# Two layers of a hybrid decoder trunk: second group's gate/up products behind the first's, the next pair gathered later, first refills in halves, sums opened on four row strips

## The chip, the cores and the metric

The kernel runs on one core of a Trainium2 chip, in one launch. The metric is device time in microseconds. TensorE multiplies, VectorE, ScalarE and GpSimd compute on vectors, and SyncE's queue issues every DMA.

## The reference, cut to what matters

Two layers, each a mixer (pooling, a recurrence, attention) and then a mixture of experts. The change lies in the mixture:

```
x = x + moe(rms_norm(x))          # 256 tokens, width 1024
logits = t @ router_w + router_b  # 32 experts, the top 4 of each token, softmax over the four
gu  = xb @ w_gate_up[e] + b_gate_up[e]      # 1024 -> 2*256, for the tokens of expert e
act = (up + 1) * gate * sigmoid(1.702 * gate)        # clamped
y   = act @ w_down[e] + b_down[e]           # 256 -> 1024
out = sum over the token's four experts of gates * y
```

Everything is float32. An expert's weights are 2 MB (gate/up) and 1 MB (down), read once per layer: 32 experts, 96 MB a layer.

## The kernel before, in words

**Tiling.** The experts stand in 14 groups of 128 token slots. A group has 1, 2 or 4 experts with 128, 64 or 32 slots each (WIDTHS): groups 0 to 3 have two experts each, experts 0 and 1, 2 and 3, and so on. Two groups make a batch (a pair), whose tokens are gathered together. From the seventh expert on, the order of the experts is sorted at run time by how many tokens they have; their numbers are read from `ids`. Tokens beyond an expert's slots go into overflow jobs, done in a tail behind group 13; in this data layer 0 has no job and layer 1 has one.

**A group's turn on TensorE** (`group_turn`, written out by hand, line 769): gate/up products of group n into bank 0 (`gate_up`, L678 the bias product that opens them, L689 the products, eight k-steps), `turn` of group n-1 (L701, L703: transposes of its activations and of its gates by slot), one `gather` chunk of the next pair (L662, products with the selection matrix; a pair takes four chunks of two k-tiles), `down` of group n-1 (L717), another gather chunk, and `combine` of group n-1 (L729: its outputs added to the four sums in banks 4 to 7). A float32 product is two passes. The experts of one group stand on separate column strips of the array. Gathers go through bank 3; VectorE (`tiles_out`, L1200) copies the odd chunks out and ScalarE (L1542) the even ones, into the token buffer of the pair (two buffers).

Group 0's turn has no group before it. It is: its gate/up products (with `ranks_by_place` between), `open_sums` (L764), the first two gather chunks of the pair of groups 2 and 3; group 1's turn has the other two. `open_sums` starts the four sums with gates^T x down biases, four products of K = 32 (the experts), with 128 tokens by 512 columns each.

**The gates.** VectorE builds the gates [128 tokens, 2, 32] (L1160); TensorE transposes them (`turn_gates`, L650) into bank 7 behind the first gather chunk, and VectorE copies 32 partitions of it to `gT`.

**VectorE at a group's products**: clamps gate and up out of bank 0 (L1255, L1256, which frees the bank), builds the owners of the next group (L1191, a condition of its bias product), then the activation (L1260, L1263) and the rest of the down outputs (L1275).

**SyncE's queue.** Six slots hold weights. Experts 0 to 5 are loaded before the stage; expert j's gate/up goes into the slot of j-6 when that one's group has done its gate/up products (`gu_ps`), and its down weights when that group's down products are done. All loads are issued in one written order: group by group, first gate/up, then down (lines 391 to 402). The down biases are loaded ahead, into the part of the token buffer that the pair of groups 2 and 3 will fill (line 387).

Of the kernel before, what the change touches and what calls it, by code (L numbers as in the profile page):

```python
# [85 lines left out]


def sorted_place(j):


    if j < FIXED:
        return j
    places = sorted(range(FIXED, E), key=lambda i: (-group_of[i].w, i))
    return FIXED + places.index(j)


def build(nc, x_in, small_a, small_b, w_in, w_out, experts, b_gate_up, b_down, consts, consts_b, out):
    with ExitStack() as ctx:
# [3 lines left out]
        def counter(name, per, base=0):  # L102
            return Counter(ctx.enter_context(nc.semaphore(name)), per, base)
# [34 lines left out]
        units = sb("units", 4 * FF)  # L138
        bdn = tokens[:, 2 * D:3 * D]
        g, u, th, act_e = (units[:, FF * n:FF * n + FF] for n in range(4))  # L140
# [46 lines left out]
        lgT = pflat[:, 0:SEQ]  # L187
        gT = pflat[:, SEQ:2 * SEQ]
        hot = pflat[:, 2 * SEQ:2 * SEQ + TT * TOPK * E].rearrange("p (t k e) -> p t k e", t=TT, k=TOPK)
        pairs = pflat[:, 3 * SEQ:3 * SEQ + TT * 2 * E].rearrange("p (t k e) -> p t k e", t=TT, k=2)  # L190
# [8 lines left out]
        by_expert = gl[:, :, :].rearrange("p a (b e) -> p (a b) e", e=E)  # L199
        gates, halfg, rank = (by_expert[:, TT * n:TT * n + TT, :] for n in range(3))  # L200

# [40 lines left out]
        loads = [sum(slot_of(j) == n for j in range(E)) for n in range(RING)]  # L242
        up_in = [counter(f"gate_up_slot{n}_landed", 16 * loads[n]) for n in range(RING)]
        down_in = [counter(f"down_slot{n}_landed", 16 * loads[n]) for n in range(RING)]
# [38 lines left out]
        gth_ps = counter("tokens_gathered", 4 * BATCHES)  # L283
        xT_dve, xT_act = counter("xT_by_dve", 2 * BATCHES), counter("xT_by_act", 2 * BATCHES)
        gu_ps, gu_rd = counter("gate_up_product", GROUPS), counter("gate_up_read", GROUPS, base=1)
        sg_ok, am_ok, act_ok = counter("tanh_done", GROUPS), counter("swiglu_half", GROUPS), counter("swiglu_done", GROUPS, base=1)
# [46 lines left out]
        def _(sp_):  # L333
# [4 lines left out]
            for l in range(DEPTH):  # L338
# [28 lines left out]
                def load_up(j):  # L367
                    sp_.dma_start(up_w[slot_of(j)], one(experts, l * E + expert(j))[:, 0:GU]).then_inc(up_in[slot_of(j)].sem, 16)

                def load_down(j):  # L370
                    sp_.dma_start(down_w[slot_of(j)], one(experts, l * E + expert(j))[:, GU:SLOT]).then_inc(down_in[slot_of(j)].sem, 16)
# [14 lines left out]
                sp_.wait_ge(*wo_ps.at(l, 12))  # L386
                sp_.dma_start(bdn[0:E, :], one(b_down, l)).then_inc(bdn_in.sem, 16)
                sp_.wait_ge(*lgT_ps.at(l, 1))
# [3 lines left out]
                for g in range(GROUPS):  # L392
                    free_up = [j for j in range(RING, E) if group_of[j - RING].n == g]
                    free_down = [j for j in range(RING, E) if group_of[j - RING].n == g - 1]
                    if free_up:
                        sp_.wait_ge(*gu_ps.at(l, g + 1))
                    for j in free_up:
                        load_up(j)
                    if free_down:
                        sp_.wait_ge(*dn_ps.at(l, 2 * g))  # L400
                    for j in free_down:
                        load_down(j)
# [24 lines left out]
        def _(pe):  # L427
# [5 lines left out]
            for l in range(DEPTH):  # L433
# [233 lines left out]
                def gate_up(p, first):  # L667

                    pe.wait_ge(*pick_ok.at(l, p.n + 1))
                    pe.wait_ge(*gu_rd.at(l, p.n))  # L670
                    if first:
                        pe.wait_ge(*xT_act.at(l, 1))
                    elif p.first:
                        pe.wait_ge(*xT_dve.at(l, 2 * p.batch + 2))
                        pe.wait_ge(*xT_act.at(l, 2 * p.batch + 2))
                    for j in p.members:
                        pe.wait_ge(*up_in[slot_of(j)].at(l, 16 * (load_of(j) + 1)))
                    pe.matmul(bank[0][:, :], pick[0:3 * E, :], b_rows[0:3 * E, :], start=True, stop=False,  # L678
                              skip_group_check=True)
                    for k in range(KD):  # L680
                        if first and k in (2, 6):
                            pe.wait_ge(*xT_dve.at(l, k // 4 + 1))
                        if first and k == 4:
                            pe.wait_ge(*xT_act.at(l, 2))
                        if first and k == 5:
# [72 lines left out]
                def open_sums():  # L758

                    pe.wait_ge(*sort_ok.at(l, SORT_STEPS))  # L760
                    pe.wait_ge(*bdn_in.at(l, 16))
                    for t in range(TT):
                        for h in range(2):
                            pe.matmul(bank[4 + 2 * t + h][:, :], gT[0:E, t * P:t * P + P], bdn[0:E, h * 512:h * 512 + 512],  # L764
                                      start=True, stop=False, skip_group_check=True)

                def group_turn(p, before, more=True, job=None):

                    gate_up(p, not before)
                    if before:  # L770
                        turn(before)
                    else:
                        open_sums()
                    unit = 0 if p.first else 2
# [102 lines left out]
        def _(dve):  # L877
# [11 lines left out]
            for l in range(DEPTH):  # L889
# [258 lines left out]
                def gate_steps():  # L1148
# [13 lines left out]
                    step(dve.tensor_scalar(halfg[:, :, :], gates[:, :, :], 0.5, None, ALU.mult))  # L1162
                    assert rs[0] == ROUTER_STEPS
# [114 lines left out]
                def group_turn(p, before=None, choose=True, spread=True, more=True, another=True, job=None):  # L1278
# [3 lines left out]
                    if before:  # L1282
                        down_rest(before)
                    if more:
                        tiles_out(p.batch + 1, 1 - p.par, 1 if p.first else 3)
# [138 lines left out]
        def _(act):  # L1424
# [3 lines left out]
            for l in range(DEPTH):  # L1428
# [144 lines left out]
                def group_turn(p, before, more=True, job=None):  # L1573
                    if before:
                        turned_out(before)
                    tanh(p)
                    if job is not None:
                        job_tiles_out(0, job)
                    if more:
                        tiles_out(p.batch + 1, 1 - p.par, 0 if p.first else 2)  # L1580
                    if before:
                        down_out(before)
                group_turn(group[0], None)
                for n in range(1, GROUPS - 2):
# [213 lines left out]
```

## Time and profile before

Three timed runs: 771.67 us median (770.66 to 773.6). The profiled execution:

| | |
|---|---|
| its own time | 765.02 us |
| its span | 763.2 us |
| granted TensorE clock, mean | 0.976 |
| busy: TensorE, VectorE, ScalarE | 708.0, 312.1, 173.7 us |
| DMA | 237.89 MB, mean 312 GB/s |
| expert stage of layer 0 and layer 1, first gate/up product | at 148.1 and 516.8 us |

Busy time of TensorE is modelled at its ends and overlaps; time on the path is read from starts. "Issue" as releaser means that the profile shows nothing that the engine waited for.

### The profile page before, as it was taken

How to read it: one execution, taken by the hardware profiler on the slowest of the kernel's cores; microseconds unless marked ns; L12 is line 12 of the kernel's file. 1: busy time of each engine (PE TensorE's matmuls, PEld its weight loads, DVE VectorE, ACT ScalarE, POOL GpSimd, SP SyncE). 2: the span in 40 equal slices, each digit the busy share in tenths (PEclk: the TensorE clock that was granted, in tenths of full speed). 3: DMA queues.
4: the chain of work that ended last, by engine and by line, in shares of the span. 5: the costliest groups of instructions: out<-in, count | busy, mean ns of one | idle time of the engine just before them, and what ended most of it. 6: DMA issues, size and time to landing. Idle time of an engine off the chain costs nothing.

```text
span 763.2 us, 9628 instructions
## 1 busy us (share of the span) xinstructions
PE 708.0 (93%) x3433; PEld 365.3 (48%) x3433; DVE 312.1 (41%) x809; ACT 173.7 (23%) x423; POOL 68.9 (9%) x90
## 2 busy tenths in 40 slices
PE   3999999899999999969699999979999999999985
PEld 2477544544445444433345845554444445444442
DVE  3067653544533332312433676364355323332223
ACT  2013333112112211211301144220122112211121
POOL 1045202000000000000002541300000000000000
PEclk9999999999999999989989999999999999999999
DMA  9970474169999999999993019514799999999941
GB/s 374 439 312 1 173 333 173 56 230 382 391 420 427 423 422 429 424 423 368 426 416 170 1 39 423 211 63 173 325 393 393 427 423 428 421 431 424 418 204 58
DMA packets 21399, 237.89 MB, mean 312 GB/s; under 512 B 2400, under 2 KB 2784, under 8 KB 3424
## 3 DMA queue, kind: packets, MB, share of 16 engines
q1 hardware_dynamic: 21344, 237.17, 75.1%
q8 instruction: 33, 0.54, 0.3%
q14 instruction: 22, 0.18, 0.1%
HBM read 236.11 MB, written 1.05 MB: 311 GB/s over the span
## 4 chain that ended last, share of the span: by engine, by line
PE 88%; DMA 4%; DVE 4%; issue 2%; ACT 1%; SPq 1%; DVEq 0%; POOL 0%; ACTq 0%; POOLq 0%
PE bank L689 25%; PE bank L717 13%; PE bank L662 8%; PE bank L475 8%; PE bank L570 7%; PE bank L729 6%; PE bank L483 5%; PE bank L497 4%; DMA ring<-experts 2%; DMA ring<-w_in 2%; PE bank L701 1%; PE bank L764 1%; PE bank L678 1%; PE bank L825 1%; PE bank L553 1%
## 5 line engine op out<-in xcount | busy, mean ns | idle before, releaser
L689 PE MATMUL bank<-ring,tokens 128*64 128x512 f32 (+2 forms) x672 | 185.7, 597 | 0.0
L1269 DVE TENSOR_SCALAR slot_home<-bank 128x256 fp32r<-128x256 f32 x28 | 11.9, 425 | 208.0 <-PE bank L703 208.0
L717 PE MATMUL bank<-ring,act_turned 128*64 128x512 f32 (+2 forms) x336 | 94.7, 597 | 1.4 <-ACT act_turned L1550 1.4
L689 PEld LDWEIGHTS bank<-ring,tokens 128*64 128x64 f32 (+2 forms) x672 | 58.5, 134 | 74.3 <-issue 74.2
L689 PE MATMUL bank<-slot,tokens 128*64 128x512 f32 (+1 forms) x192 | 85.3, 595 | 0.0
L1550 ACT COPY act_turned<-bank 128x256 f32<-128x256 f32 x28 | 10.4, 372 | 285.3 <-PE bank L703 285.3
L662 PE MATMUL bank<-selection,token_parts 128*128 128x256 f32 x448 | 70.1, 303 | 5.4 <-DVE selection L1171 3.6
L662 PEld LDWEIGHTS bank<-selection,token_parts 128*128 128x128 f32 x448 | 59.7, 200 | 24.8 <-issue 22.5
L689 PE MATMUL bank<-gate_up_slot,tokens 128*32 128x512 f32 (+1 forms) x160 | 70.6, 594 | 0.0
L475 PE MATMUL bank<-ring,hT 128*128 128x512 f32 x128 | 58.8, 622 | 4.9 <-DMA ring<-w_in 3.9
L570 PE MATMUL bank<-area,hT 128*128 128x512 f32 x128 | 59.8, 605 | 0.2
L1567 ACT ACTIVATE down_part<-bank,gcol 128x512 fp32r<-128x512 f32 x56 | 38.5, 687 | 46.0 <-PE bank L717 46.0
L729 PE MATMUL bank<-down_part,slot_home 128*128 128x512 f32 x112 | 44.5, 398 | 2.2 <-DVE down_rest_b L1275 2.2
L717 PEld LDWEIGHTS bank<-ring,act_turned 128*64 128x64 f32 (+2 forms) x336 | 27.7, 132 | 33.8 <-issue 30.1
L717 PE MATMUL bank<-slot,act_turned 128*64 128x512 f32 (+1 forms) x96 | 43.7, 597 | 0.0
L475 PEld LDWEIGHTS bank<-ring,hT 128*128 128x128 f32 x128 | 25.4, 200 | 37.4 <-issue 36.0
L483 PE MATMUL bank<-hT,ring 128*128 128x256 f32 x192 | 41.8, 379 | 0.0
L483 PEld LDWEIGHTS bank<-hT,ring 128*128 128x128 f32 x192 | 36.5, 190 | 5.8 <-issue 1.0
L717 PE MATMUL bank<-hT,act_turned 128*32 128x512 f32 (+1 forms) x80 | 36.3, 597 | 0.5 <-ACT act_turned L1550 0.5
L689 PEld LDWEIGHTS bank<-slot,tokens 128*64 128x64 f32 (+1 forms) x192 | 23.4, 128 | 24.3 <-issue 24.2
L570 PEld LDWEIGHTS bank<-area,hT 128*128 128x128 f32 x128 | 22.7, 190 | 24.4 <-issue 23.7
L1275 DVE SCALAR_TENSOR_TENSOR down_rest_a<-bank,gcol,down_part 128x512 fp32r<-128x512 f32 x28 | 21.0, 751 | 30.2 <-ACT down_part L1567 30.2
(292 smaller groups left out, 890.5 us busy)
## 6 DMA issues: line engine op xcount, KB each, us to landing
ring<-experts SPq DMA_DIRECT2D x43, 2048.0 KB, 16.0
ring<-experts SPq DMA_DIRECT2D x43, 1024.0 KB, 20.1
slot<-experts SPq DMA_DIRECT2D x12, 2048.0 KB, 14.4
gate_up_slot<-experts SPq DMA_DIRECT2D x10, 2048.0 KB, 16.6
ring<-w_in SPq DMA_DIRECT2D x6, 3072.0 KB, 13.9
slot<-experts SPq DMA_DIRECT2D x12, 1024.0 KB, 16.1
hT<-experts SPq DMA_DIRECT2D x10, 1024.0 KB, 15.2
area<-w_out SPq DMA_DIRECT2D x2, 4096.0 KB, 21.1
```

What stands on the lines that cost most here:

```text
L475: mm = pe.matmul(bank[4 + 2 * n + t][:, :], hT[:, k, t * P:t * P + P], win[:, k, 768 + 512 * n:1280 + 512 * n], start=(k == 0), stop=(k == ...
L483: mm = pe.matmul(bank[b][:, c * SEQ:c * SEQ + SEQ], win[:, k, c0 + c * P:c0 + c * P + P], hT[:, k, :], start=(k == 0), stop=(k == KD - 1))
L497: mm = pe.matmul(bank[3][:, :], hT[:, k, t * P:t * P + P], win[:, k, 1792:2304], start=(k == 0), stop=(k == KD - 1))
L570: mm = pe.matmul(bank[2 + n % 2][:, :], yT[:, k, t * P:t * P + P], wout[:, k, c * 512:c * 512 + 512], start=(k == k0), stop=(k == k1 - 1))
L662: mm = pe.matmul(bank[b][:, dt * SEQ:dt * SEQ + SEQ], xs2[:, n, t, k * P:k * P + P], sm[:, par or 0, t, :], start=(t == 0 and n == 0), sto ...
L689: mm = pe.matmul(bank[0][i * p.w:i * p.w + p.w, :], xT[:, p.par, k, c:c + p.w], up_w[slot_of(j)][:, k * 2 * FF:(k + 1) * 2 * FF], start=False,
L717: mm = pe.matmul(bank[1 + h][c:c + p.w, :], ag[:, k, c:c + p.w], down_w[slot_of(j)][:, k * D + h * 512:k * D + h * 512 + 512], start=(k == ...
L729: mm = pe.matmul(bank[4 + 2 * t + h][:, :], home[:, t * P:t * P + P], part, start=False, stop=False, skip_group_check=True)
L1269: dve.tensor_scalar(home[:, :], bank[2][:, 0:SEQ], 0.0, None, ALU.is_gt).then_inc(home_ok.sem, 1)
L1275: dve.scalar_tensor_tensor(y_lo[h][:, :], bank[1 + h][:, :], gcol[:, 0:1], y_hi[:, h * 512:h * 512 + 512], ALU.mult, ALU.subtract).then_in ...
L1550: act.copy(ag[:, :, :], bank[1][:, 0:SEQ].rearrange("p (n s) -> p n s", n=2)).then_inc(ag_ok.sem, 1)
L1567: act.activation(y_hi[:, h * 512:h * 512 + 512], bank[1 + h][:, :], ACT.Copy, scale=gcol[:, 0:1]).then_inc(y_rd.sem, 1)
```

## The change

- TensorE: `first_turns` replaces the turns of groups 0 and 1. Group 0's gate/up products, the opening of the sums, group 1's gate/up products, group 0's turn; then chunk 0 of the next pair, group 0's down, chunk 1, its combine, chunk 2, chunk 3 (into bank 1). The group of index 2 waits for its tokens step by step, as group 0 did.
- `open_sums`: product (t, h) has its operands on partitions 32(2t+h) to 32(2t+h)+31. For that the gates are written four times side by side, transposed 128 wide, and copied 128 partitions high; the down biases come from HBM as [128, 512] (halves by row strip, the pair repeated for both t) instead of [32, 1024].
- SyncE: gate/up of experts 6 to 9 is loaded in two halves, the first after k-step 4 of group 0 or 1 (`gu_half`), the second after all eight.
- VectorE and ScalarE: copies of the gather chunks in the new order.

```
+def up_pieces(j):
+    return 2 if RING <= j < RING + 4 else 1
+def up_mark(j):
+    return 16 * sum(up_pieces(i) for i in range(j + 1) if slot_of(i) == slot_of(j))
...
-        bdn = tokens[:, 2 * D:3 * D]
+        bdn = tokens[:, 2 * D:2 * D + D // 2]
...
+        gates_4 = pflat[:, 2 * SEQ:2 * SEQ + TT * 4 * E].rearrange("p (t s e) -> p t s e", t=TT, s=4)
...
+                def load_up_part(j, c):
+                    n = GU // 2
+                    sp_.dma_start(up_w[slot_of(j)][:, n * c:n * c + n], one(experts, l * E + expert(j))[:, n * c:n * c + n]
+                                  ).then_inc(up_in[slot_of(j)].sem, 16)
...
-                sp_.dma_start(bdn[0:E, :], one(b_down, l)).then_inc(bdn_in.sem, 16)
+                sp_.dma_start(bdn, one(b_down, l)).then_inc(bdn_in.sem, 16)
...
+                    in_parts = [j for j in free_up if up_pieces(j) == 2]
+                    if in_parts:
+                        sp_.wait_ge(*gu_half.at(l, g + 1))
+                    for j in in_parts:
+                        load_up_part(j, 0)
                     if free_up:
                         sp_.wait_ge(*gu_ps.at(l, g + 1))
                     for j in free_up:
-                        load_up(j)
+                        if j in in_parts:
+                            load_up_part(j, 1)
+                        else:
+                            load_up(j)
...
-                        mm = pe.transpose(bank[7][0:E, t * P:t * P + P], gates[:, t, :], ident)
+                        mm = pe.transpose(bank[7][:, t * P:t * P + P], gates_4[:, t, :, :].rearrange("p s e -> p (s e)"), ident)
...
+                    if b != 3 and par is not None:
+                        pe.wait_ge(*ylo_ok.at(l, 2))
...
+                    by_k = p.n in (0, 2)
...
+                        if by_k and k in (2, 6):
+                            pe.wait_ge(*xT_dve.at(l, 2 * p.batch + k // 4 + 1))
+                        if by_k and k == 4:
+                            pe.wait_ge(*xT_act.at(l, 2 * p.batch + 2))
...
+                        if p.n < 2 and k == KD // 2 - 1:
+                            mm.then_inc(gu_half.sem, 1)
...
-                            pe.matmul(bank[4 + 2 * t + h][:, :], gT[0:E, t * P:t * P + P], bdn[0:E, h * 512:h * 512 + 512],
+                            strip = slice(E * (2 * t + h), E * (2 * t + h) + E)
+                            pe.matmul(bank[4 + 2 * t + h][:, :], gT[strip, t * P:t * P + P], bdn[strip, :],
                                       start=True, stop=False, skip_group_check=True)
...
-                group_turn(group[0], None)
-                for n in range(1, GROUPS - 2):
+                def first_turns():
+                    gate_up(group[0])
+                    open_sums()
+                    gate_up(group[1])
+                    turn(group[0])
+                    pe.wait_ge(*sm_ok.at(l, 2))
+                    gather(1, 1, 0)
+                    down(group[0])
+                    gather(1, 1, 1)
+                    combine(group[0])
+                    gather(1, 1, 2)
+                    gather(1, 1, 3, b=1)
+                first_turns()
+                for n in range(2, GROUPS - 2):
                     group_turn(group[n], group[n - 1])
...
-                    step(dve.tensor_tensor(gates[:, :, :], pairs[:, :, 0, :], pairs[:, :, 1, :], ALU.add))
+                    step(dve.tensor_tensor(gates_4, pairs[:, :, 0, :].unsqueeze(2).broadcast_to([P, TT, 4, E]),
+                                           pairs[:, :, 1, :].unsqueeze(2).broadcast_to([P, TT, 4, E]), ALU.add))
...
-                dve.tensor_copy(gT[0:E, :], bank[7][0:E, 0:SEQ]).then_inc(gT_ok.sem, 1)
+                dve.tensor_copy(gT, bank[7][:, 0:SEQ]).then_inc(gT_ok.sem, 1)
...
# VectorE                                                  # ScalarE
+                    if p.n == 1:                          +    if more and p.n:
+                        tiles_out(1, 1, 1)                +        tiles_out(p.batch + 1, 1 - p.par, 0 if p.first or p.n == 1 else 2)
+                        tiles_out(1, 1, 3, 1)             +    if before: down_out(before)
+                    elif more and p.n:                    +    if p.n == 1:
+                        tiles_out(p.batch + 1, 1 - p.par, 1 if p.first else 3)   +        tiles_out(1, 1, 2)
```

## Rows read from the trace of the kernel before

**Rows 1.** The page: the chain that ended last, by engine.
```profile
PE 88%; DMA 4%; DVE 4%; issue 2%; ACT 1%; SPq 1%; DVEq 0%; POOL 0%; ACTq 0%; POOLq 0%
```

**Rows 2.** Chain in order of time (start us, us, what), start of both expert stages.
```profile
155.55 3.63 PE bank L764 x8
...
170.31 0.95 PE bank L662 x8
...
524.20 3.63 PE bank L764 x8
```

**Rows 3.** Timeline, TensorE (start, us, line, tiles, shapes, count, [idle before]), 155 to 178.
```profile
155.48 3.70 PE L764 MATMUL bank<-tokens,ps 32*128 32x512 f32 x8
159.10 1.22 PE L662 MATMUL bank<-selection,token_parts 128*128 128x256 f32 x8
161.25 1.22 PE L662 MATMUL bank<-selection,token_parts 128*128 128x256 f32 x8 [0.93 <-ACT tokens L1542]
162.31 0.39 PE L678 MATMUL bank<-pp 96*128 96x512 bf16 x1
177.65 0.39 PE L678 MATMUL bank<-pp 96*128 96x512 bf16 x1
```

**Rows 4.** Timeline, TensorE: two row strips; two of four column strips.
```profile
70.47 0.60 PE L514 MATMUL bank<-mixed 64*128 64x256 f32 x4
...
354.11 0.62 PE L689 MATMUL bank<-ring,tokens 128*32 128x512 f32 x1
354.13 0.62 PE L689 MATMUL bank<-ring,tokens 128*32 128x512 f32 x1
```

**Rows 5.** Timeline, VectorE, behind group 0's and in group 1's turn.
```profile
155.59 0.42 DVE L1255 TENSOR_SCALAR units<-bank 128x256 f32<-128x256 f32 x1 [0.95 <-PE bank L689]
156.27 0.27 DVE L1191 TENSOR_SCALAR pp<-cst 96x128 bf16<-96x128 f32 x1
176.27 0.87 DVE L1200 TENSOR_SCALAR tokens<-bank,pb 128x256 f32<-128x256 f32 x2
```

**Rows 6.** Timeline at the gates; then stretches (us, busy by engine, clock, DMA share, GB/s).
```profile
137.99 0.43 DVE L1140 TENSOR_TENSOR ps<-cst,tif 128x256 f32<-128x256 f32 x1
141.27 1.19 PE L662 MATMUL bank<-selection,token_parts 128*128 128x256 f32 x8 [1.79 <-DVE selection L1171]
142.22 0.23 DVE L1160 TENSOR_TENSOR gl<-ps 128x64 f32<-128x64 f32 x1
142.51 0.39 PE L650 MATMUL bank<-cst,gl 128*32 128x128 f32 x2
...
143.00:146.60 3.60, 3.60 (x20) 3.60 (x19) 2.10 (x8) 0.72 (x3) 0.00 (x0) 0.53 0.00 0
```

**Rows 7.** Stretches, as above, and SyncE's issues.
```profile
168.00:172.00 4.00, 4.00 (x25) 2.02 (x22) 1.31 (x5) 1.32 (x5) 0.00 (x0) 1.00 0.29 70
208.00:330.00 122.00, 122.00 (x673) 57.57 (x672) 43.15 (x101) 26.91 (x64) 0.00 (x0) 1.00 1.01 424
570.00:576.00 6.00, 6.00 (x34) 3.21 (x33) 3.67 (x9) 3.05 (x8) 0.00 (x0) 1.00 0.90 311
576.00:732.00 156.00, 153.68 (x856) 73.43 (x854) 53.13 (x127) 33.22 (x80) 0.00 (x0) 1.00 1.01 424
...
569.87 0.33 SPq L368 DMA_DIRECT2D slot<-experts  x1
570.97 0.33 SPq L368 DMA_DIRECT2D ring<-experts  x1
```

**Rows 8.** Waits of TensorE, 700 to 740, and timeline before group 12.
```profile
PE bank L823 <- DMA ring<-experts: 2.1, 1, 2.1
PE bank L678 <- DMA ring<-experts: 1.8, 1, 1.8
PE bank L678 <- issue: 0.5, 1, 0.5
...
337.76 0.59 PE L678 MATMUL bank<-pp 96*128 96x512 bf16 x1 [7.02 <-issue]
```

More of the change, by code:

```diff
@@ L199, in build @@
         by_expert = gl[:, :, :].rearrange("p a (b e) -> p (a b) e", e=E)
-        gates, halfg, rank = (by_expert[:, TT * n:TT * n + TT, :] for n in range(3))
+        halfg, rank = (by_expert[:, TT * n:TT * n + TT, :] for n in (1, 2))
         sel = by_expert[:, 8, :].bitcast(BF16).rearrange("p (t e) -> p t e", t=TT)
@@ L242, in build @@
         loads = [sum(slot_of(j) == n for j in range(E)) for n in range(RING)]
-        up_in = [counter(f"gate_up_slot{n}_landed", 16 * loads[n]) for n in range(RING)]
+        up_in = [counter(f"gate_up_slot{n}_landed", max(up_mark(j) for j in range(E) if slot_of(j) == n)) for n in range(RING)]
         down_in = [counter(f"down_slot{n}_landed", 16 * loads[n]) for n in range(RING)]
@@ L284, in build @@
         xT_dve, xT_act = counter("xT_by_dve", 2 * BATCHES), counter("xT_by_act", 2 * BATCHES)
+        gu_half = counter("gate_up_half_product", 2)
         gu_ps, gu_rd = counter("gate_up_product", GROUPS), counter("gate_up_read", GROUPS, base=1)
@@ L665, in gather, with gate_up @@
                     mm.then_inc(gth_ps.sem, 1)
-                def gate_up(p, first):
+                def gate_up(p):
+                    by_k = p.n in (0, 2)
                     pe.wait_ge(*pick_ok.at(l, p.n + 1))
                     pe.wait_ge(*gu_rd.at(l, p.n))
-                    if first:
-                        pe.wait_ge(*xT_act.at(l, 1))
+                    if by_k:
+                        pe.wait_ge(*xT_act.at(l, 2 * p.batch + 1))
                     elif p.first:
@@ L676, in gate_up @@
                     for j in p.members:
-                        pe.wait_ge(*up_in[slot_of(j)].at(l, 16 * (load_of(j) + 1)))
+                        pe.wait_ge(*up_in[slot_of(j)].at(l, up_mark(j)))
                     pe.matmul(bank[0][:, :], pick[0:3 * E, :], b_rows[0:3 * E, :], start=True, stop=False,
@@ L680, in gate_up @@
                     for k in range(KD):
[L681 to L685, printed above, removed]
+                        if by_k and k in (2, 6):
+                            pe.wait_ge(*xT_dve.at(l, 2 * p.batch + k // 4 + 1))
+                        if by_k and k == 4:
+                            pe.wait_ge(*xT_act.at(l, 2 * p.batch + 2))
+                        if p.n == 0 and k == 5:
                             ranks_by_place()
@@ L763, in open_sums @@
                         for h in range(2):
-                            pe.matmul(bank[4 + 2 * t + h][:, :], gT[0:E, t * P:t * P + P], bdn[0:E, h * 512:h * 512 + 512],
+                            strip = slice(E * (2 * t + h), E * (2 * t + h) + E)
+                            pe.matmul(bank[4 + 2 * t + h][:, :], gT[strip, t * P:t * P + P], bdn[strip, :],
                                       start=True, stop=False, skip_group_check=True)
                 def group_turn(p, before, more=True, job=None):
-                    gate_up(p, not before)
+                    gate_up(p)
                     if before:
                         turn(before)
-                    else:
-                        open_sums()
                     unit = 0 if p.first else 2
@@ L1159, in gate_steps @@
                     settle()
-                    step(dve.tensor_tensor(gates[:, :, :], pairs[:, :, 0, :], pairs[:, :, 1, :], ALU.add))
+                    step(dve.tensor_tensor(gates_4, pairs[:, :, 0, :].unsqueeze(2).broadcast_to([P, TT, 4, E]),
+                                           pairs[:, :, 1, :].unsqueeze(2).broadcast_to([P, TT, 4, E]), ALU.add))
                     settle()
-                    step(dve.tensor_scalar(halfg[:, :, :], gates[:, :, :], 0.5, None, ALU.mult))
+                    step(dve.tensor_scalar(halfg[:, :, :], gates_4[:, :, 0, :], 0.5, None, ALU.mult))
                     assert rs[0] == ROUTER_STEPS
@@ L1283, in group_turn @@
                         down_rest(before)
-                    if more:
+                    if p.n == 1:
+                        tiles_out(1, 1, 1)
+                        tiles_out(1, 1, 3, 1)
+                    elif more and p.n:
                         tiles_out(p.batch + 1, 1 - p.par, 1 if p.first else 3)
@@ L1578, in group_turn @@
                         job_tiles_out(0, job)
-                    if more:
-                        tiles_out(p.batch + 1, 1 - p.par, 0 if p.first else 2)
+                    if more and p.n:
+                        tiles_out(p.batch + 1, 1 - p.par, 0 if p.first or p.n == 1 else 2)
                     if before:
                         down_out(before)
+                    if p.n == 1:
+                        tiles_out(1, 1, 2)
                 group_turn(group[0], None)
@@ L1784 @@
     consts_b = np.concatenate([np.triu(np.ones((P, P)), 1), np.ones((P, P))], axis=1).astype(ml_dtypes.bfloat16)
+    halves = A(b_down).reshape(DEPTH, E, 2, D // 2).transpose(0, 2, 1, 3).reshape(DEPTH, 2 * E, D // 2)
+    b_down_rows = np.concatenate([halves] * TT, axis=1)
     arrays = {
@@ L1788 @@
         "w_out": w_out_p.reshape(DEPTH, P, -1), "experts": experts,
-        "b_gate_up": np.concatenate([A(b_gate_up)] * 3, axis=1), "b_down": A(b_down), "consts": consts, "consts_b": consts_b,
+        "b_gate_up": np.concatenate([A(b_gate_up)] * 3, axis=1), "b_down": b_down_rows, "consts": consts, "consts_b": consts_b,
     }
```

## The prediction

> **What bounds the kernel now.** I read the page's chain first, then the chain in order of time through the start of both expert stages, then the timeline around each step that the change touches, and last the waits and stretches of the DMA queue.
>
> TensorE carries 88% of the chain that ended last [rows 1]. From the first group on, the expert stage is one almost unbroken TensorE sequence in each layer, so a microsecond taken off TensorE there is one off the span, if weights arrive in time. At its start stand, behind the first group's products, the opening of the sums (3.63 us from 155.55) [rows 2] and two gathers with a pause between them; the timeline names that pause: 0.93 us for ScalarE's copy of tokens out of bank 3 [rows 3]. Layer 1 repeats it all 368.65 us later (524.20) [rows 2], so each step is priced once and counted twice.
>
> The weights are the second bound. In 208 to 330 the queue moves 424 GB/s with a share of 1.01, and again in 576 to 732; before that it has room (70 GB/s in 168 to 172, 311 in 570 to 576) [rows 7]. Near layer 1's end TensorE waits for weights, 1.8 us at group 13 and 2.1 us at the overflow job [rows 8]. A gain of TensorE in layer 1 is therefore real only if the stream of weights ends earlier by as much.
>
> **The change, part by part.** The clock of the sum is the start of a group's bias product (L678). Before, group 1's starts at 162.31 and group 2's at 177.65, 15.34 us apart [rows 3]. That turn (gate/up, turn, gather, down, gather, combine) keeps its content and inner order; only the gathers in it are another pair of chunks.
>
> *Sums on four strips.* Before, four products of K = 32 in two passes each, all on partitions 0 to 31: 8 passes in 3.70 us, the next instruction 3.62 us after the first. One 512-column pass lasts 0.62, so passes start (3.70 - 0.62)/7 = 0.44 us apart [rows 3, 4]. After, the four stand on four row strips and in four banks. Do strips overlap? On two row strips four passes of 256 columns take 0.60 us in all: one pass of 512 columns is as long, so that is two starts, not four. On four column strips first passes of different experts start within 0.02 us [rows 4]. Four row strips are in no row, so: at best two starts, 3.62 - 6 x 0.44 = 0.98 us; in pairs 1.86; without overlap 3.62. I take 0.98, since both kinds of strips in the rows overlap fully. Each product keeps its shape, so there is nothing below 0.98.
>
> By the Trainium skill, TensorE: Matmul & The Clock Gate, "Part 3: Packing small matmuls", four row tiles of K = 32 and N = 512 gained 3.07x: an estimate of 3.62/3.07 = 1.18 us, 0.2 more than mine.
>
> *Group 1's products right behind.* TensorE is ready at 155.48 + 0.98 = 156.46. The products need bank 0 read out and the owners built, three VectorE steps from 155.59 on, of which the last ends at 156.27 + 0.27 = 156.54 [rows 5]; from such an end to TensorE's start it takes 0.06 us (gates at 142.45, transposes at 142.51) to 0.1 [rows 6]. So the bias product starts at 156.65 against 162.31, 5.66 us earlier. This handover lay hidden under the sums and gathers; with that cover gone it costs 0.19 us, and strips faster than 1.17 us bring nothing. Behind the waiting product TensorE holds only its own later work, for which nobody waits before group 1's end.
>
> *Two gathers moved.* Of the next pair's four gathers, two now run inside group 1's turn, in the old places, and two behind its combine. They cost again what gathers cost: 0.95 us [rows 2] to 1.22 [rows 3], 2.2 for both (1.9 to 2.44). The pause of 0.93 goes, since between gathers in bank 3 there is now other work, and the last uses bank 1. Late could be the third: it needs VectorE's copy out of bank 3, which in the turn of before ends at 176.27 + 0.87 = 177.14 [rows 5], while TensorE is free at 177.65 [rows 3]. So no wait; at worst 0.93 comes back. Group 2's products need the last chunks only at their fifth and seventh of eight steps, 3.5 and 5 us in, against 1 us for a copy. Group 2's bias product: 156.65 + 15.34 + 2.2 = 174.19 against 177.65: 3.46 us earlier.
>
> *Gates written four times.* L1160 writes 64 elements per partition in 0.23 us; L1140 wrote 256 in 0.43. TensorE waits for just this step (it starts L650 0.06 us behind it) [rows 6] and is busy from there to group 0's products, so +0.20, and +0.02 for transposes that load 128 columns of weights instead of 32: 0.22 lost a layer. Bounds: nothing, if writing more is cheap; 0.35, if loads add 0.07 each. The copy of the turned gates keeps its 256 elements per partition. The clock is granted at 0.53 from 143.0 to 146.6 (1.2 GHz in most of it), after 1.79 us of idle ahead of the first gather [rows 6]; the added 0.2 us of idle may stretch that by as much, inside the bounds.
>
> *Refills in halves.* SyncE issues loads 1.1 us apart (569.87, 570.97) [rows 7]. The first halves for experts 6 and 7 go out when half of group 0's products are done, 3.5 us earlier, and those for 8 and 9 in the same way in group 1; four issues more a layer, 4.4 us of SyncE's time, fall where it stands idle waiting for group 1's products (the queue's gap of 168 to 172). Does it pay? With 4 MB in 9.9 us at 424 GB/s the loads behind groups 0 and 1 and the first two down weights (2 MB, 4.9 us) are through by about 178; group 2's loads leave when its products end, at 174.2 + 7.4 = 181.6. So the queue idles for some 4 us where before it was busy, and from group 2 on each load leaves when TensorE frees its slot, 3.46 us earlier, with or without halves. The last under-filled stretch, 570 to 576, begins with group 3's loads (569.87) [rows 7]; they move too, so the full stream ends 3.46 us earlier and both waits near the end keep their size. Bounds: the stream doesn't move in layer 1 (3.2 us lost), or moves so much further that the waits go (1.8 + 2.1 won). The larger table of down biases (256 KB for 128) is loaded well ahead of the stage.
>
> *Sum.* 3.46 - 0.22 = 3.24 us a layer, 6.5 for both. The profiled execution took 765.02 us around its span of 763.2, and becomes 758.5. The median of the runs shown is 6.65 us above it; I carry that over unscaled: 771.67 - 6.5 = 765.2 us.
>
> *A stop that stays.* Layer 0 idles TensorE for 7.02 us before group 12, layer 1 only 0.5 at the same place, both with no releaser in the profile [rows 8]. Layer 1 has an overflow job and layer 0 none, so there they take different branches; I count the stop as bound to the branch, moving with it.
>
> **Rivals.**
> 1. *Strips overlap only in part*: passes start strictly in order, each product's second behind its first and beside the next one's first. That is five starts, 0.98 + 3 x 0.44 = 2.3 us; TensorE is ready at 157.8, 1.15 us worse a layer: 767.5. For it: four row strips are in no row. Against: the 0.60 us of two row strips [rows 4]; in order it would be three starts.
> The Trainium skill, same page and section, says that matmuls go in "strict FIFO, no reordering", which for two-pass products would give this case; by the row of two strips the trace disagrees.
> 2. *Strips don't overlap at all*: group 1 starts at 159.2, 2.6 us worse a layer: 0.6 us left of 3.24, 770.4. The change would then not do what it says. For it only that four writers to four banks are unseen.
> 3. *The weight stream becomes layer 1's bound*: it ends when it did, and TensorE waits 3.2 us more at group 13 and the job: 768.4. For it: 156 us at full rate and two waits already. Against: its start hangs on TensorE's frees.
> 4. *The end waits vanish too*, because the stream gains more than TensorE: up to 3.9 more, 761.3. For it: halves give it 3.5 us at the start. Against: it idles afterwards.
> 5. *Slower: VectorE late at group 1's start, and the clock falls behind it.* The handover is on the path now, 0.19 us by the rows. After 1.79 us of idle TensorE lost (1 - 0.53) x 3.6 = 1.7 us to the lower clock [rows 6]. A wait of 1.8 us here, if it brought the same, would turn the sign: -3.24 + 1.6 + 1.7 = +0.1 us a layer. Slower by over 0.5% it is from a wait of 3.6: -3.24 + 3.4 + 1.7 = +1.9 a layer, 775.4. For it: VectorE builds a selection and the spread gates right before. Against: it stood idle 0.95 us before it read the bank [rows 5].
>
> **Numbers.** The forecast has 0.62, rival 1 0.08, 2 0.08, 3 0.08, 4 0.09, 5 0.05. The forecast's own range is 763.3 to 767; with the others, 8 in 10 lie in 761.3 to 769.5. Less than 0.5% (3.9 us) can't be told from no change, so faster needs under 767.8. Faster: the forecast, rival 4 and most of 1, 0.77; same: rivals 2 and 3, a rest of 1, 0.18; slower 0.05.
>
> **What would show it.** Right: the sums' eight passes span 1.1 us for 3.70; group 1's bias product starts 1.2 us after them, with no pause behind ScalarE's copy, and group 2's 18.7 us after them (was 22.2); L1160's step takes 0.43; the queue idles some 4 us between group 0's down weights and group 2's loads; waits of 1.8 and 2.1 us still near layer 1's end. Wrong: the sums' passes 0.44 us apart beyond the second start, over 0.5 us of wait at a moved gather, half clock near 157, the 7.02 us stop grown or in both layers, or end waits grown by 3 us.

## The result, and the profile after

The changed kernel takes 761.24 us (median of 4 runs, 759.74 to 763.47) against 771.25 us for the kernel before, run beside it: ratio 0.9867, 95% interval 0.9834 to 0.9900. It is 10.0 us faster where 6.5 were forecast. The sign is as forecast, the size is not, and the time lies just below the range (761.3 to 769.5). Ratios and intervals here and below leave out two slow executions, both of e1 (857.36 and 1474.69 us; its median is 773.0 with them and 772.9 without).

The two profiled executions differ by less: 765.02 us before, 759.74 after. So the first question is why the timed runs gained 10.0 us and the pair of traces 5.3. First what the pair shows. The chain of the changed kernel in order of time (start us, us, what), layer 0 from the end of group 0's products to the start of group 2's; the rows that answer to [rows 2]:

```profile
155.58 1.07 PE bank L796 x8
156.65 0.37 PE bank L707
157.02 7.02 PE bank L718 x32
164.04 0.37 PE bank L732 x2
164.41 0.22 PE bank L734 x2
164.62 0.95 PE bank L689 x8
165.57 3.58 PE bank L748 x16
169.16 1.14 PE bank L689 x8
170.29 1.84 PE bank L760 x8
172.13 1.91 PE bank L689 x16
174.04 0.23 PE bank L707
174.27 1.86 PE bank L718 x7
```

The opening of the sums is L796, the bias product L707, gate/up L718, gathers L689, down L748, combine L760. The sums take 1.07 us of the chain for 3.63, both deferred gathers together 1.91, and no pause is left. The timeline around the sums, TensorE and VectorE, for [rows 3] and [rows 5]:

```profile
155.51 1.14 PE L796 MATMUL bank<-tokens,ps 32*128 32x512 f32 x8
156.63 0.39 PE L707 MATMUL bank<-pp 96*128 96x512 bf16 x1
173.88 0.39 PE L707 MATMUL bank<-pp 96*128 96x512 bf16 x1
...
156.30 0.28 DVE L1236 TENSOR_SCALAR pp<-cst 96x128 bf16<-96x128 f32 x1
170.59 0.87 DVE L1245 TENSOR_SCALAR tokens<-bank,pb 128x256 f32<-128x256 f32 x2
```

Group 1's bias product starts 1.12 us behind the sums' start (before 6.83), group 2's 18.37 us behind it (before 22.17): 3.80 us a layer, forecast 3.46. The last addition of layer 1 starts at 750.40 for 757.54, so 7.1 us of the chain are gone. The span gave 1.8 us of that back in a place that the change doesn't touch: the output leaves SyncE at 751.63 and the span ends 6.3 us later, before at 758.77 and 4.4 us later. That is spread and no part of the change: over all thirteen profiles this last piece lasts 4.4 to 6.3 us, 5.7 in e1 (the kernel before) and 4.9 in e9 (the changed one).

The gates (for [rows 6]), and the queue where I expected it to idle (stretches: us, busy by engine, clock, DMA share, GB/s):

```profile
142.00 0.42 DVE L1204 TENSOR_TENSOR ps<-ps 128x256 f32<-128x256 f32 x1
142.49 0.52 PE L675 MATMUL bank<-cst,ps 128*128 128x128 f32 x2 [0.25 <-DVE ps L1204]
...
180.00:182.00 2.00, 2.00 (x14) 0.92 (x10) 0.03 (x1) 0.09 (x1) 0.00 (x0) 1.00 0.07 20
```

Waits of TensorE over the whole span (line, what for, us in total, times, longest), for [rows 8]:

```profile
PE bank L707 <- issue: 7.4, 2, 6.9
PE bank L867 <- DMA ring<-experts: 2.0, 1, 2.0
PE bank L707 <- DMA ring<-experts: 1.9, 1, 1.9
```

The stop before group 12 and both waits for weights near layer 1's end have kept their size (7.02, 2.1 and 1.8 before): the stream moved with TensorE.

### The profile page after: what moved, and what is told of

Same layout as the page of the kernel before. It is cut to its first block, busy times and chain, and to the rows that moved or that the text cites. A ratio compares the mean times of both kernels' runs of the same rounds, so it can differ in the third digit from the quotient of the medians.

```text
span 757.9 us, 9674 instructions
## 1 busy us (share of the span) xinstructions
PE 702.6 (93%) x3433; PEld 363.2 (48%) x3433; DVE 313.6 (41%) x809; ACT 173.9 (23%) x423; POOL 68.3 (9%) x90
## 4 chain that ended last, share of the span: by engine, by line
PE 87%; DMA 4%; DVE 4%; issue 2%; ACT 1%; SPq 1%; DVEq 0%; POOL 0%; ACTq 0%; POOLq 0%
PE bank L718 25%; PE bank L748 13%; PE bank L500 8%; PE bank L689 8%; PE bank L595 7%; PE bank L760 6%; PE bank L508 5%; PE bank L522 4%; DMA ring<-experts 2%; DMA ring<-w_in 2%; PE bank L732 1%; PE bank L707 1%; PE bank L869 1%; PE bank L578 1%; PE bank L734 1%
## 5 line engine op out<-in xcount | busy, mean ns | idle before, releaser
L718 PE MATMUL bank<-ring,tokens 128*64 128x512 f32 (+2 forms) x672 | 185.8, 597 | 0.0
L748 PE MATMUL bank<-ring,act_turned 128*64 128x512 f32 (+2 forms) x336 | 94.7, 597 | 1.4 <-ACT act_turned L1598 1.4
L718 PEld LDWEIGHTS bank<-ring,tokens 128*64 128x64 f32 (+2 forms) x672 | 58.5, 134 | 74.4 <-issue 74.2
L718 PE MATMUL bank<-slot,tokens 128*64 128x512 f32 (+1 forms) x192 | 85.3, 595 | 0.0
L689 PE MATMUL bank<-selection,token_parts 128*128 128x256 f32 x448 | 69.4, 302 | 3.6 <-DVE selection L1216 3.6
L718 PE MATMUL bank<-gate_up_slot,tokens 128*32 128x512 f32 (+1 forms) x160 | 70.6, 594 | 0.0
L689 PEld LDWEIGHTS bank<-selection,token_parts 128*128 128x128 f32 x448 | 59.7, 200 | 21.1 <-issue 20.9
L760 PE MATMUL bank<-down_part,slot_home 128*128 128x512 f32 x112 | 44.6, 398 | 2.2 <-DVE down_rest_b L1320 2.2
L748 PEld LDWEIGHTS bank<-ring,act_turned 128*64 128x64 f32 (+2 forms) x336 | 27.7, 132 | 33.8 <-issue 30.1
L748 PE MATMUL bank<-slot,act_turned 128*64 128x512 f32 (+1 forms) x96 | 43.7, 597 | 0.0
L748 PE MATMUL bank<-hT,act_turned 128*32 128x512 f32 (+1 forms) x80 | 36.3, 597 | 0.5 <-ACT act_turned L1598 0.5
L718 PEld LDWEIGHTS bank<-slot,tokens 128*64 128x64 f32 (+1 forms) x192 | 23.4, 128 | 24.3 <-issue 24.2
```

Source lines behind the costliest of these rows:

```text
L748: mm = pe.matmul(bank[1 + h][c:c + p.w, :], ag[:, k, c:c + p.w], down_w[slot_of(j)][:, k * D + h * 512:k * D + h * 512 + 512], start=(k == ...
L760: mm = pe.matmul(bank[4 + 2 * t + h][:, :], home[:, t * P:t * P + P], part, start=False, stop=False, skip_group_check=True)
```

## The experiments

The kernel before was timed beside all of them: 771.02 us beside e1 to e4, 771.51 beside e5 to e8, 770.04 beside e9 to e11 (medians). e1 to e4 and e9 to e11 ran on one chip, e5 to e8 on another. Where two experiments of different chips are set against each other (e5, e6 and e8 against e2, e3 against e6), their ratios to the kernel before are the fairer measure, and both are given.

**e1, the kernel before again.** No edit; a profile from the chip on which it was also timed.

> The kernel before, unchanged, profiled on the chip where it is also timed. Open: its timed runs (771.25 us) lie 6.2 us above its first profiled execution (765.02), the changed kernel's (761.24) only 1.5 above its own (759.74), so 3 to 5 us of the 10.0 gained are in no pair of traces yet. Theory A (a stop of the old program that differs between chips or executions: a branch whose code loads slowly, or weights that land late): the profiled span here is about 769 us, and one stretch is longer than in the first trace by 4 us or more, most likely between group 11 and the job in layer 1. Theory B (edges: loading x, storing out): the span is longer only before the first product or after the last addition, by 4 us. Theory C (spread): the profiled execution is again at 765 and the timed ones near 771, with nothing to see.

Measured: 773.0 us, ratio 1.0027 (1.0002 to 1.0052), profiled execution 769.14 us, span 767.3. There is a longer stretch, as theory A had it, but neither at the place nor from the causes that it named. The chain of this execution, layer 0:

```profile
155.12 3.63 PE bank L764 x8
158.75 1.39 PE bank L662 x8
...
161.06 2.08 PE bank L662 x8
163.13 0.45 PE bank L678
163.59 8.38 PE bank L689 x32
```

The same passes as in [rows 2], but the gathers take 1.39 and 2.08 us for 1.16 and 1.22, and group 1's products 8.38 us for 7.02. The reason is in the stretches of both profiles of the kernel before (the clock is the third number from the end), first those of the trace that the prediction was made from:

```profile
155.00:170.00 15.00, 14.07 (x64) 6.09 (x61) 4.60 (x16) 1.25 (x3) 0.00 (x0) 1.00 0.71 281
522.00:537.00 15.00, 14.07 (x65) 6.00 (x63) 5.90 (x20) 1.25 (x3) 0.00 (x0) 1.00 0.70 280
```

then those of e1:

```profile
155.00:170.00 15.00, 14.07 (x51) 6.61 (x51) 4.60 (x16) 1.25 (x3) 0.00 (x0) 0.77 0.71 281
522.00:537.00 15.00, 14.07 (x60) 6.27 (x58) 6.35 (x22) 1.26 (x3) 0.00 (x0) 0.89 0.66 262
```

Behind the sums TensorE's clock was granted at its lower level, 1.2 of 2.4 GHz, for a part of the stretch in both layers, while TensorE was as busy as before (14.07 of 15 us). In the first trace it was not. The mean granted clock says which of the two is the rule: 0.976 in the first profiled execution, 0.964 to 0.971 in the nineteen of the kernel before that ran beside e1 to e4. Of the 49 beside all experiments two had 0.975 or more, and they are the two shortest (766.14 and 766.83 us). Over all such executions time goes with it: of those beside e5 to e8 the shortest took 766.14 us at 0.975, the longest 776.67 us at 0.960.

**e2, the changed kernel again.**

> The changed kernel, unchanged, on the same chip. All theories: ratio to before 0.987 again (761 against 771). Theory A: from the first product to the last addition it is shorter than e1's by 7.1 us (the steps that two traces already show) plus e1's longer stop. Theory B: by 7.1 us only.

Measured: 760.49 us, ratio 0.9866 (0.9828 to 0.9905). Both stretches stand at 1.00. From the sums' start in layer 0 to the last addition it is 9.8 us shorter than e1 (751.84 - 156.37 against 760.36 - 155.12). The steps' 7.1 and e1's half clock behind the sums, some 4.3 (the table below), would make 11.4; against that e1 had full clock in layer 1's first gathers (1.00 in 507 to 519) and e2 had not (0.86), which is worth 1.7.

**e3, one strip.** The changed order, with the sums' products back on partitions 0 to 31 (one strip is 32 of the array's 128 rows).

```
-    pe.matmul(bank[4+2*t+h][:, :], gT[strip, t*P:t*P+P], bdn[strip, :], start=True, ...)
+    pe.matmul(bank[4+2*t+h][:, :], gT[0:E, t*P:t*P+P], bdn[0:E, h*512:h*512+512], start=True, ...)
```

> The changed kernel with the four opening products back on one strip, with the old table of down biases; all else as changed. The strips' part as the traces show it: group 1's bias product 1.12 us after the sums start becomes 3.62, so +2.5 us a layer, +5.0 in all: 766. Rival (strips bring nothing beyond the cover of the handover, or weights are the bound in layer 1): +2.5 us or less in all, as only layer 0 would show it.

Measured: 768.9 us, ratio 0.9966 (0.9941 to 0.9992), so 8.4 us slower than e2 where 5.0 was my price. Its stretches:

```profile
155.00:170.00 15.00, 15.00 (x47) 4.37 (x43) 3.73 (x14) 0.42 (x1) 0.00 (x0) 0.77 0.76 296
522.00:537.00 15.00, 15.00 (x58) 4.93 (x56) 5.48 (x20) 0.42 (x1) 0.00 (x0) 0.89 0.73 280
```

The clock fell as in e1, though the pause of 0.93 us and the gathers are gone from this place and TensorE stood busy for all of the 15 us. So the pause isn't needed for the fall. That the passes on one strip are the cause is not shown yet.

**e4, refills whole.**

```
-    return 2 if RING <= j < RING + 4 else 1
+    return 1
```

> The changed kernel with experts 6 to 9 loaded whole again, in the old place of the queue. My theory: halves move nothing, since the queue idles 4 us before group 2's loads: within 0.3 us of e2, waits at layer 1's end unchanged at 1.9 and 2.0. Rival (the earlier start of the stream is worth something later): 1 to 4 us slower than e2, with the end waits grown by as much.

Measured: 759.76 us, ratio 0.9864 (0.9825 to 0.9902); e2 had 760.49. The halves are worth nothing that can be measured, as forecast. The waits didn't stay, though: group 13 waited 0.4 us instead of 2.3 (e2), the job 2.1 instead of 2.0, and both profiles' last additions start within 1.3 us. I have no reason for the first wait's change; it brought nothing, as the job's weights land last.

**e5, strips alone.** The kernel before with the wider gates, the new table and the four strips; order, pause, gathers and refills as before.

```
     group_turn(group[0], None)       # the old order stays
...
+    strip = slice(E * (2*t+h), E * (2*t+h) + E)
+    pe.matmul(bank[4+2*t+h][:, :], gT[strip, t*P:t*P+P], bdn[strip, :], start=True, ...)
```

> The kernel before with the strips alone (gates four times wide, table of down biases in rows, sums on four strips); order, gathers and refills as before, the pause behind ScalarE's copy too. Theory K (clock: in most executions of the kernel before, TensorE's clock is granted at 0.5 for 3 to 5 us from 3 to 7 us after the sums' eight passes on one strip; the passes bring it about): passes save 2.5 us a layer, the wider gates cost 0.2, and the half-clock stretches go, which are worth (25.17 - 22.49) = 2.7 us in layer 0 of the second profile of before and some 1.6 in layer 1: 771.0 - 4.6 - 4.3 = 762, granted clock 1.00 in 158 to 168 and 526 to 536. Rival P (the pause of 0.93 us or the two gathers at that place bring it about): the stretches stay, 766.4. Rival W (weights): clock as in K but under 4 us gained.

Measured: 763.63 us, ratio 0.9897 (0.9850 to 0.9944): 7.9 us under the kernel before. Both stretches at 1.00, pause in place:

```profile
155.00:170.00 15.00, 14.07 (x81) 6.03 (x79) 6.36 (x22) 1.26 (x3) 0.00 (x0) 1.00 0.69 271
522.00:537.00 15.00, 14.07 (x79) 5.99 (x78) 6.35 (x22) 1.26 (x3) 0.00 (x0) 1.00 0.70 275
```

This agrees with theory K (762), but does not decide alone: rival P's 766.4 lies inside the interval, and the first trace of the kernel before had both stretches at 1.00 with the sums on one strip. Rival P falls by e3, where the clock fell without the pause, and by e7.

**e6 and e7, full height.** The same eight passes of 512 columns, one behind the other, but over all 128 partitions, so that they cost TensorE what one strip cost. e6 does it in the changed kernel, e7 in the kernel before (the quarter is taken back where the sorted gates are read).

```
+    dve.tensor_scalar(gT, bank[7][:, 0:SEQ], 0.25, None, ALU.mult)       # four copies of the gates, a quarter each
+    pe.matmul(bank[4+2*t+h][:, :], gT[:, t*P:t*P+P], bdn[:, h*512:h*512+512], start=True, ...)   # biases four times
```

> The changed kernel with the opening products one behind the other again, as in e3, but over all 128 partitions (four copies of the gates times a quarter, the down biases four times): the same eight passes of 512 columns at the same time, with four times the rows. Theory K in the form that one strip's passes are what the chip counts as little work: no half clock in 158 to 168, 760.5 + 5.0 = 765.5. Rival D (it is the place and length of the stretch, not its rows): clock falls as in e3, 768.9.

> The kernel before with its opening products over all 128 partitions in the same eight passes: nothing of the time of the passes changes, the pause and order stay, the gates' wider write costs 0.2 us a layer. Theory K: the half-clock stretches behind the sums go, 771.0 - 4.3 + 0.4 = 767.1 (at the first profile of before, which had none of them, 765.0 + 0.4). Rivals P and D: 771.4 with the stretches in place.

Measured: e6 765.91 us, ratio 0.9917 (0.9882 to 0.9951), 5.4 us slower than e2 (by ratios 3.9) and 3.0 faster than e3 (by ratios 3.8). e7 767.4 us, ratio 0.9944 (0.9920 to 0.9968), 4.1 us faster than the kernel before without a single pass less. The stretches of e6:

```profile
155.00:170.00 15.00, 15.00 (x69) 5.90 (x68) 6.04 (x22) 0.80 (x3) 0.00 (x0) 1.00 0.91 345
522.00:537.00 15.00, 15.00 (x66) 5.14 (x64) 5.49 (x20) 0.42 (x1) 0.00 (x0) 1.00 0.73 281
```

and of e7:

```profile
155.00:170.00 15.00, 14.07 (x65) 6.07 (x62) 4.61 (x17) 1.25 (x3) 0.00 (x0) 1.00 0.71 281
522.00:537.00 15.00, 14.07 (x63) 6.20 (x64) 6.33 (x22) 1.25 (x3) 0.00 (x0) 1.00 0.71 280
```

One profile at 1.00 would prove little, as the first one of the kernel before shows. But of the three profiles with the sums on one strip two have the fall behind them in both layers (e1, e3), of the ten others (four strips or full height) none. And the timed runs agree: beside e7 the median granted clock of the kernel before is 0.966, of e7 0.9725, an estimate of (0.9725 - 0.966) x 770 = 5 us of TensorE's time; e3 has 0.968, e6 0.974.

What a fall costs can be read between e3 and e6, whose TensorE work behind the sums is the same. The start of the sums and of group 2's bias product (TensorE's timeline, both layers), first e3:

```profile
155.83 4.01 PE L795 MATMUL bank<-tokens,ps 32*128 32x512 f32 x8
180.02 0.39 PE L707 MATMUL bank<-pp 96*128 96x512 bf16 x1
526.82 3.69 PE L795 MATMUL bank<-tokens,ps 32*128 32x512 f32 x8
549.42 0.39 PE L707 MATMUL bank<-pp 96*128 96x512 bf16 x1
```

then e6:

```profile
157.83 3.70 PE L795 MATMUL bank<-tokens,ps 128*128 128x512 f32 x8
178.61 0.39 PE L707 MATMUL bank<-pp 96*128 96x512 bf16 x1
527.74 3.70 PE L795 MATMUL bank<-tokens,ps 128*128 128x512 f32 x8
548.53 0.39 PE L707 MATMUL bank<-pp 96*128 96x512 bf16 x1
```

That distance in all the kernels (us):

| | sums | order | layer 0 | layer 1 | clock behind the sums |
|---|---|---|---|---|---|
| before, first profile | one strip | old | 22.17 | 22.17 | full |
| e1, before again | one strip | old | 24.85 | 23.77 | falls |
| e7 | full height | old | 21.98 | 21.98 | full |
| e5 | four strips | old | 19.62 | 19.62 | full |
| e3 | one strip | new | 24.19 | 22.60 | falls |
| e6 | full height | new | 20.78 | 20.79 | full |
| e2 | four strips | new | 18.38 | 18.39 | full |

This separates the two things that the strips do. Their time is e6 against e2, 2.40 us a layer, 4.8 in both. The clock is e7 against the kernel before on one chip, 4.1 us by medians (4.5 with the 0.4 that the wider gates cost), and e3 against e6, 5.2 in the table (3.4 and 1.8) and 3.0 by medians. Place and number of the passes are the same in e3 and e6; only their height differs.

**e8, warm before the first gather.** By now the other half-clock stretch looked worth a try: the one behind TensorE's idle ahead of the first gather [rows 6].

```
+                keep_warm(3, 14)        # 14 bfloat16 products into an unused bank
                 pe.wait_ge(*x0_ok.at(l, 2))
```

> The changed kernel with 14 small bfloat16 products (0.11 us each, into bank 3, not used) in TensorE's 1.8 us of idle before the first gather. Theory K2 (the half clock of 3.6 us in the gathers comes from that idle): the clock stays 1.00 in 141 to 149 in both layers, 1.7 us a layer less: 757.1. Rival: the clock falls all the same or a little later, 760.5; or the products run into the gather's start, 761.

Measured: 758.6 us, ratio 0.9830 (0.9786 to 0.9873), 1.9 us under e2 (by ratios 2.8). The clock, first of the changed kernel, then of e8:

```profile
141.00:149.00 8.00, 7.70 (x44) 6.59 (x46) 5.22 (x21) 1.68 (x4) 0.00 (x0) 0.79 0.00 0
```

```profile
141.00:149.00 8.00, 7.59 (x55) 5.59 (x54) 5.70 (x24) 1.68 (x4) 0.00 (x0) 1.00 0.00 0
378.00:382.00 4.00, 2.98 (x13) 2.61 (x13) 2.35 (x8) 1.84 (x5) 0.00 (x0) 0.50 1.10 439
382.00:386.00 4.00, 4.00 (x6) 1.49 (x6) 3.40 (x21) 0.00 (x0) 0.00 (x0) 0.53 0.93 388
```

The fall is gone and the stretch from the mixer's last long run of products to group 0's first is 1.5 us shorter in each layer (30.48 for 31.99 us in layer 1). Of the 3.4 us expected, 1.9 to 2.8 arrived. In the profiles 0.9 us went again at the stop before group 12: the stop took 7.11 us for e2's 6.67, and group 12's products behind it, partly at half clock, 9.04 for 8.60.

**e9 to e11.** e9 is the changed kernel as reference; e10 adds to e8 the idle at the opening of a layer; e11 is e10 with whole refills.

```
+                if l:
+                    keep_warm(3, 36)
                 transpose_tokens()
+                keep_warm(7, 18 if l else 26)
```

> The changed kernel as it is, on the chip of the two beside it, as their reference: 760.5 by e2.

> e8 and, in addition, small bfloat16 products in the idle before and behind the transposes that open a layer (36 before them in layer 1; 18 behind them in layer 1, 26 in layer 0). Theory K2: TensorE enters the first projection at full clock; in e8 it is granted 0.50 in 378 to 382 and 0.53 in 382 to 386, some 1.9 us of products lost from 381.6 on, and in layer 0 eight passes take 5.65 us where they need 3.5, 2.2 us lost, so 758.6 - 4.1 = 754.5 if both come back. Rival: the products of layer 1 start late or run into the transposes, or w_in's landing sets the start, and nothing is left: 758.6.

> e10 with experts 6 to 9 loaded whole. By e4 halves are worth nothing: equal to e10 within 0.3 us. Rival: with TensorE's sequence some 6 us shorter the stream is nearer to being the bound, and the earlier halves save 0.5 to 2 us of the waits near layer 1's end.

Measured: e9 759.74 us (ratio 0.9851, 0.9810 to 0.9892), e10 752.84 us (0.9771, 0.9730 to 0.9812), e11 754.39 us (0.9779, 0.9738 to 0.9820). e10 lies 6.9 us under e9 (752.84 where theory K2 had 754.5) and is the fastest here, 17.2 us under the kernel before. Its stretches at layer 1's first projection, where e8 has 0.50 and 0.53:

```profile
378.00:382.00 4.00, 4.00 (x24) 2.62 (x23) 3.45 (x18) 1.21 (x4) 0.00 (x0) 1.00 1.08 428
382.00:386.00 4.00, 4.00 (x11) 1.85 (x10) 1.76 (x11) 0.00 (x0) 0.00 (x0) 1.00 0.98 421
```

e11 against e10 is 1.5 us by medians with spreads that overlap (752.45 to 754.77 and 752.6 to 755.24): halves are still not shown to be worth anything, and the rival's 0.5 to 2 us are not excluded.

## Why the prediction was right or wrong

**Sums on four strips, the step that failed.** The time of the passes was right: 1.12 us to the next instruction for a forecast of 0.98 to readiness and 1.17 with the handover, and e6 against e2 gives 2.40 us a layer for the forecast's 3.62 - 1.17 = 2.45. The Trainium skill, TensorE: Matmul & The Clock Gate, "Part 3: Packing small matmuls", states 3.07x; here eight passes went from 3.70 to 1.14 us, 3.2x, so the figure and the trace agree. Rival 1 needed five starts, 2.3 us, and is out: no strip waited for another's second pass. What the term left out is what the old passes did to what follows: in e1 the clock stood at 0.50 for 6.8 us in layer 0 and 3.4 in layer 1, and by e7 that costs the median 4.1 us. The forecast priced one strip only by its own duration and put what follows it at nothing.

**The carried difference.** The sum was made against one profiled execution, and its distance to the timed median (6.65 us) was added unscaled. That was the place to see it: the difference held the cost of something that the change removes. e1's execution lies 4.1 us above the first one, and its falls behind the sums cost 4.3 (2.68 and 1.60 in the table). A distance of that size, left without a place, should have widened the lower end.

**Rival 5** looked for a falling clock at this very place, but after the change and from a wait of TensorE. It stood there before the change, and in e3 it came without a wait.

**Group 1 right behind.** Forecast 0.19 us of wait for the owners. The bias product starts 0.05 us after VectorE's step ends (156.30 + 0.28), 1.12 us behind the sums' start. In e5, where a gather stands behind the sums and waits for nothing, it starts 1.07 us behind them. So the wait cost 0.05 us and not 0.19, and readiness came at 1.07 and not 0.98; the two errors nearly cancel.

**Two gathers moved.** The pause went, and the third gather did not wait: VectorE's copy ended at 170.59 + 0.87 = 171.46, TensorE reached the gather at 171.97. Both cost 1.91 us for a forecast of 2.2, the lower end of the bounds; that is most of the 0.34 us a layer by which the step gave 3.80 and not 3.46. The order alone, e5 to e2 in the table, is 1.24 us a layer, 2.5 in both, where the forecast's terms (3.46 less 3.62 - 0.98 = 2.64 for the strips) leave it 0.82 a layer. The medians agree roughly: 2.1 us from the kernel before to e3 (with the wider gates in it), 3.1 from e5 to e2 (2.4 by ratios).

**Gates written four times.** 0.42 us for 0.43 forecast, TensorE's transposes 1.44 us behind the first gather's start for 1.24. Right.

**Halves and the stream.** The queue idled from about 179 to 182 (20 GB/s in 180 to 182), some 3 us for the 4 forecast, group 2's loads left at 182.05 (forecast behind 181.6), and e4 found no worth in halves. Right in what it concluded.

**Sum.** In the traces 3.80 - 0.20 = 3.6 us a layer, 7.1 on the chain; forecast 6.5. In timed runs 10.0 to 10.5. Its parts by the runs: time of the passes 5.1 (two layers of 22.17 - 19.62), order 2.5, wider gates -0.4, halves 0, and the clock behind the sums 4.1 (e7 against before, interval 2.5 to 6.2). That makes 11.3, some 1 us more than was timed, which is inside the interval of the last part.

What stays open: why the first profiled execution of the kernel before was one without the fall, and why the fall is twice as long in layer 0 as in layer 1 (6.8 and 3.4 us in e1 and in e3).

## What to carry to other kernels

Before pricing a change from one trace, compare its mean granted clock and its own time with those of the timed runs; a distance of 6 us between them can be a cost with a place, and the change may stand on it. A run of matmuls that uses a quarter of the array's rows can cost something behind it too, here 4.1 us, beside the 4.8 that four strips save in the passes themselves: spread small-K products over row strips, or try them at full height, and look at the clock of the stretch that follows. Where TensorE idles ahead of a long run of products and the clock falls behind the idle, fill it with small products into an unused bank: 1.8 us of idle before the first gather in e8, and the idles at the opening of a layer besides in e10, 6.9 us together.

## What the runs showed of the hardware that I had not expected

TensorE's clock fell to 1.2 GHz while the engine was busy without a gap: in e3 it was granted 0.77 over 155 to 170, with 15.00 of 15 us busy. What TensorE did before was eight passes of 512 columns on 32 rows (4.0 us there); with the same passes on 128 rows (e6) the clock stayed at 1.00. The fall shows behind the passes rather than in them: in e1 they end at 158.7, the clock falls at 159.5, and full clock is back at 166.3, long after TensorE had gone over to full-height gathers and group 1's products. In e3 it fell during the last pass, which took 0.90 us for 0.59. The stretches around the fall in e1:

```profile
156.00:159.00 3.00, 3.00 (x9) 1.25 (x8) 0.96 (x3) 0.38 (x1) 0.00 (x0) 1.00 0.67 169
159.00:167.00 8.00, 7.07 (x27) 3.90 (x27) 2.80 (x11) 0.84 (x2) 0.00 (x0) 0.57 1.01 430
167.00:170.00 3.00, 3.00 (x16) 0.98 (x14) 0.00 (x0) 0.00 (x0) 0.00 (x0) 1.00 0.21 87
```

So my first account of e1 in the expectations of e5 (3 to 5 us long) was too short for layer 0: the fall begins 0.7 us behind the last pass and lasts 6.8 us. In layer 1 it begins 2.4 us behind the last pass and lasts 3.4.

The Trainium skill, TensorE: Matmul & The Clock Gate, "Part 1: The HAM clock gate (the "warmup" mystery)", describes the gate as run-variable, so that one kernel can meet it at different phases. The traces agree: the kernel before had the fall behind the sums in both layers of e1 and in neither of its first profile, and the one behind the idle before the first gather is absent in layer 0 of e3 and in layer 1 of e1 and e5. In layer 0 of e5 and e6 that one is longer instead (0.57 over 141 to 149, where the first trace has 0.79), so that the mean clock of those two profiles, 0.969, is no better than e1's, and e6's profiled execution (768.49 us) lies above its median: a mean over the whole span does not say where the clock fell.
